# Placing the split weights and two input tiles at other byte offsets within 128 bytes of SBUF

### What is the reference?

```python
h = rms_norm(x, norm_mix_pre)
proj = h @ w_in                                   # 1024 -> IN_WIDTH
...
for i in range(N_BRANCHES):
    gate = jax.nn.sigmoid(h @ w_gate[i] + b_gate[i])
    merged = merged + gate * (branches[i] @ w_branch_up[i])
x = x + rms_norm(merged @ w_out, norm_mix_post)
h2 = rms_norm(x, norm_mlp_pre)                    # "mlp_in" holds its two parts
u = jax.nn.relu(h2 @ w_mlp_in)                    # 1024 -> 4096
x = x + rms_norm((u * u) @ w_mlp_out, norm_mlp_post)
...
proj = jnp.einsum('btd,de->bte', h, lp['w_in'])   # second layer, 11 slots of 512; "mixer_in" holds h
...
return jnp.einsum('bte,ed->btd', cat, lp['w_out']), h_final
```

### What does the change do?

`weights_parts` gets 64 bytes per partition ahead of it, 64 behind it, and 32 bytes at the end of each of its four pieces. The pieces (slot, part) = (0, high), (0, low), (1, high), (1, low), all of which began at 0 within 128 bytes, begin at 64, 96, 0 and 32. `mlp_in` gets 64 bytes ahead of it and begins at 0 (before: 64). `mixer_in`, allocated from the other end, gets 32 bytes behind it and begins at 32 (before: 64). No instruction is added or removed, and no slice read by one changes its shape.

```diff
@@ -104,7 +104,9 @@
         self.open_block = None
         self.sb("right_tiles_at_64_bytes", [P, 8], side="right")
         self.raw = self.sb("weights_raw", [P, 2, WK * P])
-        self.parts = self.sb("weights_parts", [P, 2, 2, WK * P], F32R)
+        self.sb("lines_ahead_of_parts", [P, 16])
+        self.parts = self.sb("weights_parts", [P, 2, 2, WK * P + 8], F32R)
+        self.sb("lines_behind_parts", [P, 16])
         self.psum = ctx.enter_context(nc.psum_tensor("psum", [P, 8, HALF], F32))
@@ -5318,6 +5320,7 @@
         plain, early = branches(nc, c, t, merged_ctx, (times, plus, gate))
         mlp_ctx = ExitStack()
+        c.sb("lines_ahead_of_mlp", [P, 16], ctx=mlp_ctx)
         h = c.sb("mlp_in", [P, KT, 2, S], F32R, ctx=mlp_ctx)
@@ -5327,6 +5330,7 @@
         y = c.sb("y", [P, KT, S], side="right")
         mix_ctx = ctx.enter_context(ExitStack())
+        c.sb("lines_behind_mixer", [P, 8], ctx=mix_ctx, side="right")
         mixer_in = c.sb("mixer_in", [P, KT, 2, S], F32R, ctx=mix_ctx, side="right")
```

### Where does the old version spend its time?

One profiled execution on the slowest core, in us unless ns is written; L12 is line 12 of the kernel. 1 busy time (PEld: TensorE's weight loads), 2 busy tenths in 40 slices (PEclk: granted clock), 3 DMA queues, 4 the chain that ended last, 5 costly groups with the idle time before them and its releaser, 6 DMA issues.

```text
span 2667.0 us, 34884 instructions
## 1 busy us (share of the span) xinstructions
PE 2588.1 (97%) x14276; PEld 2048.9 (77%) x14276; DVE 1649.1 (62%) x2139; ACT 1142.8 (43%) x1688; POOL 162.1 (6%) x290
## 2 busy tenths in 40 slices
PE   7999999999999999999999999999999999999999
PEld 6878777666877866778888878888876788888777
DVE  4374553444344355874987767756667799963854
ACT  5462222343433445553455455344478722234131
POOL 0111210000100000100121100000000000000000
PEclk9999999999999999999999999999999999999999
DMA  4413321200323211661343478863211111113341
GB/s 167 141 59 67 58 44 58 66 33 32 115 67 110 65 37 55 211 244 48 119 168 137 162 252 302 272 224 127 82 40 52 55 64 57 58 52 115 110 172 50
DMA packets 104574, 289.74 MB, mean 109 GB/s; under 512 B 11240, under 2 KB 16136, under 8 KB 104416
## 3 DMA queue, kind: packets, MB, share of 16 engines
q1 hardware_dynamic: 81120, 208.01, 23.1%
q0 software_dynamic: 23296, 79.51, 9.2%
HBM read 225.54 MB, written 61.93 MB: 108 GB/s over the span
## 4 chain that ended last, share of the span: by engine, by line
PE 42%; DVE 5%; ACT 2%; DMA 1%; issue 1%; DVEq 0%; SPq 0%; ACTq 0%
PE psum L319 17%; PE psum L3580 16%; PE psum L3876 3%; PE psum L5255 2%; PE psum L368 1%; DMA weights_raw_second<-in_w_mlp_back 1%; PE psum L384 0%; DVE pool_arena L4982 0%; PE psum L3934 0%; DVE lru_convolved L4454 0%; PE psum L4537 0%; PE psum L4331 0%; DMA weights_raw<-in_gain_rows 0%; ACT lru_gated_input L4374 0%; DVE weights_parts L286 0%
## 5 line engine op out<-in xcount | busy, mean ns | idle before, releaser
L319 PE MATMUL psum<-mixer_in,weights_parts 128*128 128x512 f32 x2016 | 468.1, 393 | 2.2 <-DVE weights_parts L286 2.2
L319 PEld LDWEIGHTS psum<-mixer_in,weights_parts 128*128 128x128 f32 x2016 | 377.1, 188 | 93.8 <-issue 9.7
L514 PE MATMUL psum<-hidden,weights_parts 128*128 128x512 f32 x1536 | 405.0, 411 | 6.1 <-ACT early_gate L537 5.3
L514 PEld LDWEIGHTS psum<-hidden,weights_parts 128*128 128x128 f32 x1536 | 284.8, 192 | 82.0 <-issue 15.3
L3580 PE MATMUL psum<-mixer_in,weights_parts 128*128 128x512 f32 x1104 | 255.5, 391 | 0.0
L286 DVE TENSOR_TENSOR weights_parts<-weights_raw,weights_parts 128x1024 fp32r<-128x1024 f32 (+2 forms) x110 | 107.4, 977 | 237.2 <-ACT weights_parts L268 237.1
L319 PE MATMUL psum<-hidden,weights_parts 128*128 128x512 f32 x1104 | 253.5, 391 | 0.0
L3580 PE MATMUL psum<-mlp_in,weights_parts 128*128 128x512 f32 x1080 | 250.9, 392 | 1.3 <-DVE weights_parts L3430 1.2
L3580 PEld LDWEIGHTS psum<-mixer_in,weights_parts 128*128 128x128 f32 x1104 | 207.3, 188 | 45.4
L319 PEld LDWEIGHTS psum<-hidden,weights_parts 128*128 128x128 f32 x1104 | 207.3, 188 | 45.5 <-issue 0.2
L3580 PEld LDWEIGHTS psum<-mlp_in,weights_parts 128*128 128x128 f32 x1080 | 202.5, 188 | 47.0 <-DVE weights_parts L3430 2.9
(11 more groups left out here) (569 smaller groups left out, 4065.0 us busy)
## 6 DMA issues: line engine op xcount, KB each, us to landing
weights_raw<-in_w_in SPq DMA_DIRECT2D x69, 512.0 KB, 3.6
hidden_sums_scratch<-y POOLq DMA_DIRECT2D x84, 256.0 KB, 2.7
weights_raw<-in_w_gate SPq DMA_DIRECT2D x32, 512.0 KB, 3.7
gate_scratch<-early_gate SPq DMA_DIRECT2D x64, 256.0 KB, 2.2
gate<-gate_scratch POOLq DMA_DIRECT2D x32, 512.0 KB, 4.4
weights_raw<-in_w_mlp_back SPq DMA_DIRECT2D x30, 512.0 KB, 5.4
weights_raw_second<-in_w_mlp_back SPq DMA_DIRECT2D x30, 512.0 KB, 4.4
mod_weights<-in_mod_w POOLq DMA_DIRECT2D x48, 256.0 KB, 3.9
```

What stands on the lines that cost most here:

```text
L319: mm = nc.tensor.matmul(c.psum[:, bank + h, 0:cols], c.parts[:, s, wp, at], moving(k, xp, h), start=(n < halves), stop=(n >= halves * (3 * ...
L514: mm = nc.tensor.matmul(c.psum[:, bank, :], c.parts[:, s, wp, at], self.hidden[:, k, xp, h * HALF:(h + 1) * HALF], start=(k == 0 and n == ...
```

### How fast was the old version?

| | |
|---|---|
| time, median of 2 runs | 2669.41 us (2668.94 to 2669.88) |
| span of the profiled execution | 2667.0 us |
| PE (matmul) busy | 2588.1 us, 97% of the span, 14276 instructions |
| PEld (weight load) busy | 2048.9 us, 77%, 14276 instructions |
| DVE (VectorE) busy | 1649.1 us, 62% |
| ACT (ScalarE) busy | 1142.8 us, 43% |
| POOL (GpSimd) busy | 162.1 us, 6% |
| granted TensorE clock | 0.9 or more of full speed in each of 40 slices |
| HBM traffic | 225.54 MB read, 61.93 MB written, 108 GB/s |

### What was predicted before the run?

The prediction took TensorE, through the pace of its matmuls, to bound the kernel where the change acts. The terms it could price summed to zero, so it forecast no change: 2666 us, with a range of 2638 to 2688.

### Faster or slower?

New time over old: 1.0072, so slower.

The changed kernel takes 2688.43 us (2687.27 to 2689.58, 2 runs) against 2669.41 us (2668.94 to 2669.88). The ratio is 1.0072 with a 95% interval of 1.0054 to 1.009: 19 us slower, within the 2% forecast as likeliest, but 0.4 us above the stated range and not unchanged.

The account below looks back on a forecast made before the run.

Parts of the forecast that it names:

- TensorE bounds the kernel there, and only the pace counts: Groups reading the moved tiles: TensorE waits 2.2, 0.0 and 1.3 us before 468.1, 255.5 and 250.9 us of busy time.
- Tile, source and traffic leave the pace within 1.2 ns, so the sum of the priced terms is zero: Matmul runs compared: paces of 229.0, 228.9, 228.0 and 227.8 ns taken as even, so the change was priced at zero.
- A weight load takes 188 ns inside 229, so some ns more stay hidden: Weight loads between matmuls: a load some ns quicker or slower should stay hidden inside the 229 ns pace.
- reserved term: Placement itself may cost: 3 ns on each of 4200 matmuls, 13 us either way.
- reserved case: All products against split weights share the 3 ns placement cost: about twice 13 us.
- slower case: `mlp_in` with (1, high), `mixer_in` with (1, low) collide: 55 us, 2724 us; chance 0.07 for slower by over 2%.

### Why was the prediction wrong?

**The main cause.** The time of one matmul with its weight load depends on where the moving operand (the tile that streams past the loaded weights) begins relative to the weights, within 256 bytes. The weights lie in `weights_parts` as a high and a low piece in each of two slots. The kernel before had the moving tiles 64 bytes behind all four pieces in every stage that multiplies by the split weights, and one matmul every 228.9 ns. The change lost that relation in all these stages, by moving the pieces, and in some the tiles too, and the mean step of the 8208 matmuls against split weights went from 229.15 to 232.00 ns: 2.85 ns on 7600 steady intervals, 21.7 us, for 19 us measured. With the pieces moved alone the kernel took 2686.25 us, with the tiles moved alone 2688.33 us, with both 2688.43 us. With moving tiles and pieces equal within 256 bytes it took 2656.95 us, less than the kernel before, and the step was 226.7 ns.

| moving start minus weights start, within 256 bytes | ns per matmul, all pieces alike |
|---|---|
| 0 | 226.7 |
| 64 | 228.9 |
| 32 | 233.3 |
| 128 | 232.4 to 233.3 |
| 192 | 233.3 |

The last row is of the kernel before, where the last stage reads `weights_parts` as the moving operand against weights in `mixed_parts`. It stands in that trace between two runs at difference 0 (start us, length us, what, count):

```profile
2593.94 7.07 PE L5255 MATMUL psum<-out_row_weights,mixed_parts 128*128 128x512 f32 x30
2600.84 2.96 PE L5255 MATMUL psum<-weights_parts,mixed_parts 128*128 128x512 f32 x12
```

By their start times the 11 intervals of the second line are 233 or 234 ns each, and those of the first settle at 226 and 227 ns.

**A second part of the cause: unlike pieces.** The table holds for high and low piece at one place. In the changed kernel all four lie apart, and there the price of each pair alone doesn't give the pace. Against `hidden` its slot 0 has the high piece at difference 0, the best one, for four products of six, and still six matmuls take 1391.7 ns in place of 1373.3. Four at 226.7 leave 242.5 ns for each of the other two, more than any difference costs with pieces alike. So at least 18 ns of a step come from the pieces lying apart, unless difference 224, which no run has alone, costs that much by itself. How the 2.85 ns divide between the two parts wasn't isolated.

**"TensorE bounds the kernel there, and only the pace counts": right.** The stretch from 1700 to 1800 us was full before and after, at a granted clock of 1.00 (2.4 GHz), with 439 and 433 matmuls. Over the whole kernel TensorE was idle 76.1 us after and 78.9 us before, so no wait took part in the loss.

**"Tile, source and traffic leave the pace within 1.2 ns, so the sum of the priced terms is zero": this is the step that failed.** The runs compared, `mixer_in` at 229.0 ns and `glu_parts` at 228.9 ns, have one and the same difference of 64 bytes, so their agreement said nothing of the change. The prediction said so itself and still took zero for the likeliest case. The one run with another difference, `mixed_parts` as weights and `out_row_weights` moving, both at 192 within 256, was put down as another equal value at 228.0 ns. In the kernel before, the intervals of the next such run, less the first, are at 227.0 ns: the effect was in the trace, rated as noise because its size was looked at and not its regularity. Paces at one difference repeat to 0.1 ns in this trace, so a gap of 2 ns was a signal, and the 233.3 ns shown above was a louder one. The fourth pace compared, 227.8 ns from 439 matmuls in 100 us, was no pace at all: the count takes in matmuls that only reach into the stretch, and the unbroken runs there go at 228.9 ns.

**"A weight load takes 188 ns inside 229, so some ns more stay hidden": wrong.** The mean load was 188 ns in the groups against `mixer_in` before, after, and in the quickest kernel, while the pace of the long run took the values 229.0, 232.0 and 226.9 ns. The slack between load and next load didn't absorb the cost; its length is what changed (93.8 us in all in the largest group before, 99.5 us after, 90.3 us with equal starts). The duration of the load record is no measure of what the placement costs.

The Trainium skill, page "TensorE: Matmul & The Clock Gate", section "Back-to-back issue gap", gives a sustained spacing of about 131 ns and an isolated one of about 216 ns for 512 columns. No trace here agrees with either for these FP32R products with a load each: the lowest steady value is 226.7 ns, and none of the page's formulas has a term for the operands' places.

**The size of the reserved term was right, its weight was not.** The prediction priced 3 ns on 4200 matmuls at 13 us and "about twice that" if all products against split weights share it. Measured are 2.85 ns on 7600 intervals. Added to the 2669.4 us before, that is 2694 us, but the range ended at 2688 us: it didn't hold the prediction's own reserved case, and the measured 2688.43 us fell 0.4 us outside. Its middle was also low, since a sum of zero gives 2669 us and 2666 was forecast without a term for the 3 us. Without any row on the new placement, a slower and a quicker pace were open, and the middle was taken; that the range was missed by no more than 0.4 us is luck.

**The slower case was the wrong way round.** It had pieces and tiles at the same offset collide, for 55 us on 880 matmuls. Equal starts within 256 bytes are the best ones measured: 226.7 ns. It also counted in units of 128 bytes, as the change is described. With all operands at 64 within 128, `mlp_in` took 233.3 ns and `mixer_in` 226.8 ns, and 128 bytes more of padding brought `mlp_in` to 226.6 ns.

The Trainium skill, page "SBUF — State Buffer", section "Operand start alignment", asks only that a start is a multiple of the element size and says of itself that this is about legality, not speed. All starts here meet that rule, and the pace still varies from 226.7 to 233.4 ns, so by this case's runs a legal start isn't always an equally fast one.

What stays open: why the relation counts (the runs show the pace, not the place in the hardware where the operands meet); whether other differences, 96, 160 or 224, are good or bad with all pieces alike; and why difference 128 gives 232.4 ns in some runs of matmuls and 233.3 in others, even of the same tiles. Pieces of a slot that lie apart cost more than their pairs taken alone: with the high piece at 64 and the low one at 0, six matmuls took 1378.6 ns in the first layer and 1373.3 in the MLP, against 1369; what sets that rest wasn't isolated.

### What carries over to other kernels?

Where a stream of matmuls with a weight load each is the bound, let the moving tile and the weights begin at the same place within 256 bytes, and with them both parts of a split operand too: here that took 0.4% off the kernel for 256 bytes of padding, 2656.95 against 2668.23 us. An allocation of any other size ahead of one of the two can undo it without a changed instruction, so compute the starts of both within 256 after each change. To see it in a trace, divide the length of an unbroken run, less one matmul, by its count less one, and compare runs whose operands begin differently; mean durations of matmuls and loads hardly show it.

### What did the runs show of the hardware?

- One matmul of 512 columns with its load took 226.7, 228.9 or 232.4 to 233.4 ns at a granted clock of 1.00, by the byte offset between its operands; the load record stayed at 187 to 188 ns.
- The operand that streams and the one that is loaded can be either tile: `weights_parts` as the moving one took 233.3 ns at difference 192 and 226.7 at difference 0, where padding had brought it there.
- The relation counts, not the place: with both operands 32 bytes further on, six matmuls took 1374.3 ns against 1373.3; with only the weights 32 bytes on, 1400.3. Difference 32 took 1399.9 and 1400.3 ns at two pairs of places (128 and 160, 160 and 192), and difference 0 settled at 226 and 227 ns an interval with both operands at 192 and, where all tiles lay 32 bytes on, with both at 224.
- A period of 128 bytes is too short to describe it (233.3 and 226.8 ns at the same place within 128). One of 256 fits all runs: before the change `hidden` begins at 192 and `mixer_in` at 448 within 512, and both ran at 228.9 ns.
- Two harms of the same kind didn't add: the pieces moved alone cost 19 us, the tiles moved alone 21 us (both on another chip than the changed kernel), and both together 19 us.
